# Values with v as 64-column weights, attention gate projected transposed, probabilities scaled ahead of their transpose

### What is the reference?

```python
u = rms_norm(h, norm_gain[layer])
z = jnp.einsum('bsd,de->bse', u, w_in[layer])
...
# dsa_attention, for each block of 128 queries
att = jnp.where(valid[:, None], att, -jnp.inf)
p = jax.nn.softmax(att, axis=-1)
out = jnp.einsum('bhqk,bqkhd->bqhd', p, vg.astype(jnp.float32))
...
y_a = y_a * jax.nn.silu(g_a)
...
y_r = y_r * jax.nn.silu(g_r)
mix = jnp.concatenate([y_a, y_r], axis=-1)
h = h + jnp.einsum('bse,ed->bsd', mix, w_out[layer])
```

### What does the change do?

The attention gate's chunk is projected ahead of the retention gate's, with the weights as the stationary operand, so that its result has gate columns on partitions and tokens along the row. Its scale by token is therefore a row: the four per-partition values are spread by GpSimd, turned by four transposes and kept as `half_rstd_row`. The probabilities are multiplied by the reciprocal of their sum by ScalarE before they are transposed. The value product takes v as stationary operand (64 columns) and the transposed probabilities as the streamed one, two heads to the two halves of the partitions, so that its result has the gate's layout. Blocks 0 and 1 of the result wait in `qT` for the gate. Only the retention's half of `mix` is transposed by TensorE. One search round is taken out of slots 16 and 17 each and comes in later slots; of a slot's rounds only the first stands ahead of the reciprocal.

```diff
-C_V, C_RQK, C_RV, C_RG, C_AG = 3, 4, 5, 6, 7
+C_V, C_RQK, C_RV, C_AG, C_RG = 3, 4, 5, 6, 7
...
-        n = min(4 if g <= 9 else 3 if g <= 17 else 2, ROUNDS * (MT - 1) - done)
+        n = min(4 if g <= 9 else 3 if g <= 15 else 2, ROUNDS * (MT - 1) - done)
...
+                    if c == C_AG:
+                        e = slice(m * P, (m + 1) * P)
+                        pe.matmul(o, hi[:, kk, e], xT_hi[:, k, :], start=first, stop=False)
+                        pe.matmul(o, lo[:, kk, e], xT_hi[:, k, :], start=False, stop=False)
+                        mm = pe.matmul(o, hi[:, kk, e], xT_lo[:, k, :], start=False, stop=last)
+                        continue
...
+            def turn_rstd():
+                pe.wait_ge(rstd_spread, 1)
+                pe.wait_ge(t_evac, 3 * MT)
+                pe.wait_ge(klo_done, MT)
+                for m in range(MT):
+                    mm = pe.transpose(mid_ps[:, m * P:(m + 1) * P], junk[:, m * P:(m + 1) * P], ident)
+                mm.then_inc(rstd_turned, 1)
...
             def values(s):
                 b, p = s // PAIRS, s % PAIRS
-                if p == 0 and b >= 1:
-                    pe.wait_ge(y_att_psum, b)
-                for hh in range(2):
-                    h = 2 * p + hh
-                    pe.wait_ge(pt_evac, 2 * s + hh + 1)
-                    for j in range(b + 1):
-                        mm = pe.matmul(att_ps[:, h * HD:(h + 1) * HD], probT[:, hh, j * P:(j + 1) * P],
-                                       v_att[:, j, h * HD:(h + 1) * HD], start=(j == 0), stop=(j == b))
+                if p == 0 and 1 <= b <= STASHED:
+                    pe.wait_ge(y_stashed, b)
+                elif p == 0 and b > STASHED:
+                    pe.wait_ge(att_mixed, b)
+                pe.wait_ge(pt_evac, 2 * s + 2)
+                for j in range(b + 1):
+                    for hh in range(2):
+                        h = 2 * p + hh
+                        mm = pe.matmul(att_ps[64 * hh:64 * hh + 64, p * P:(p + 1) * P], v_att[:, j, h * HD:(h + 1) * HD],
+                                       probT[:, hh, j * P:(j + 1) * P], start=(j == 0), stop=(j == b))
                 mm.then_inc(pv_done, 1)
             def transpose_probs(s):
...
-                    pe.wait_ge(exp_done, 2 * s + hh + 1)
+                    pe.wait_ge(p_scaled, 2 * s + hh + 1)
...
             def transpose_mix(m):
-                pe.wait_ge(att_mixed, m + 1)
                 pe.wait_ge(ret_mixed, m + 1)
                 pe.wait_ge(pt_evac, 2 * steps_before_mix(m))
-                for half in range(2):
-                    if m >= 1:
-                        pe.wait_ge(mixlo_done, 2 * (m - 1) + half + 1)
-                    for j in range(KH):
-                        e = (KH * half + j) * P
-                        mm = pe.transpose(trans_ps[half][:, j * P:(j + 1) * P], mix[:, m, e:e + P], ident)
-                    mm.then_inc(mixT_mm, 1)
+                if m >= 1:
+                    pe.wait_ge(ret_lo_done, m)
+                for j in range(KH):
+                    e = ATT_W + j * P
+                    mm = pe.transpose(trans_ps[1][:, j * P:(j + 1) * P], mix[:, m, e:e + P], ident)
+                mm.then_inc(mixT_mm, 1)
...
+            def scale_probs(s):
+                b = s // PAIRS
+                act.wait_ge(rden_done, s + 1)
+                for hh in range(2):
+                    pr = prob[:, hh, 0:cols(b)]
+                    act.activation(pr, pr, ACT.Copy, scale=rden[:, s % 2, hh:hh + 1]).then_inc(p_scaled, 1)
+
+            def stash_y(b):
+                act.wait_ge(pv_done, PAIRS * (b + 1))
+                act.wait_ge(q_lo_done, b + 1)
+                act.activation(qT[:, :, b * P:(b + 1) * P], att_ps[:, :].rearrange("p (a t) -> p a t", a=PAIRS),
+                               ACT.Copy).then_inc(y_stashed, 1)
...
+            def reciprocal(s):
+                b, p = s // PAIRS, s % PAIRS
+                dve.wait_ge(exp_done, 2 * s + 2)
+                if s >= 2:
+                    dve.wait_ge(p_scaled, 2 * (s - 1))
+                dve.reciprocal(rden[:, s % 2, :], den[:, b % 2, 2 * p:2 * p + 2]).then_inc(rden_done, 1)
...
                 if 0 <= g - ATT0 < STEPS:
                     masked_max(g - ATT0)
...
                 if block_split_at(g) is not None:
                     block_q_lo(block_split_at(g))
+                for r in rounds_at(g)[:1]:
+                    topk_round(r)
+                if 0 <= g - ATT0 < STEPS:
+                    reciprocal(g - ATT0)
...
-                for r in rounds_at(g):
+                for r in rounds_at(g)[1:]:
                     topk_round(r)
```

More of the change, by code:

```diff
@@ L36 @@
           ("ret_v", BASE + IDX_W + 2 * RH * RQK, RH * RV),
-          ("ret_gate", BASE + IDX_W + 2 * RH * RQK + RH * RV, RH * RV),
-          ("att_gate", 3 * ATT_W, ATT_W)]
+          ("att_gate", 3 * ATT_W, ATT_W),
+          ("ret_gate", BASE + IDX_W + 2 * RH * RQK + RH * RV, RH * RV)]
 NCH = len(CHUNKS)
@@ L57 @@
 STEPS = MT * PAIRS
-RET0 = MT * C_RG
+RET0 = MT * C_AG
+STASHED = 2
 TOPK0 = 6
@@ L213, in hymba_layer @@
         mix = sb("mix", [P, MT, 2 * ATT_W])
+        attT = mix[:, :, 0:ATT_W]
         first_in = [t[:, :, :].rearrange("p m c -> p (m c)") for t in (mix, x_h)]
@@ L226, in hymba_layer @@
         q_pad = sb("q_pad", [P, 2, 2, P])
+        half_rstd_row = sb("half_rstd_row", [P, SEQ])
         state = zt[:, :, :].rearrange("p n (a e) -> p n a e", a=2)
@@ L235, in hymba_layer @@
         den = small[:, 24:40].rearrange("p (b h) -> p b h", b=2)
-        rden, acoef = small[:, 40:48], small[:, 48:56]
+        rden = small[:, 40:44].rearrange("p (s h) -> p s h", s=2)
         ret_ms, ret_r, rcoef = small[:, 56:60], small[:, 60:64], small[:, 64:68]
@@ L276, in hymba_layer @@
             "klo_done q_hi_done q_rest_done q_lo_done qk_done max_done negmax_done exp_done")
-        pt_done, pt_evac, pv_done, att_step, y_att_psum, att_mixed = sems(
-            "pt_done pt_evac pv_done att_step y_att_psum att_mixed")
-        tanh_done, rgate_done, agate_psum = sems("tanh_done rgate_done agate_psum")
+        rden_done, p_scaled = sems("rden_done p_scaled")
+        pt_done, pt_evac, pv_done, y_stashed, att_mixed = sems(
+            "pt_done pt_evac pv_done y_stashed att_mixed")
+        tanh_done, rgate_done, az_done, agate_done = sems("tanh_done rgate_done az_done agate_done")
+        rstd_spread, rstd_turned, rstd_row_done = sems("rstd_spread rstd_turned rstd_row_done")
         q_pad_zeroed, q_padded = sems("q_pad_zeroed q_padded")
@@ L284, in hymba_layer @@
         ret_mm, ret_sq, ret_step, y_ret_psum, ret_mixed = sems("ret_mm ret_sq ret_step y_ret_psum ret_mixed")
-        mixT_mm, mixhi_done, mixlo_done = sems("mixT_mm mixhi_done mixlo_done")
+        mixT_mm, att_hi_done, att_lo_done, ret_hi_done, ret_lo_done = sems(
+            "mixT_mm att_hi_done att_lo_done ret_hi_done ret_lo_done")
         h_part, h_added, h_gained, h_sq, h_step, left_ready, right_ready, h_sq_last = sems(
@@ L428, in proj @@
                         pe.wait_ge(z_done, g - MT + 1)
-                    elif MT + 2 <= g < MT * C_RG + 2:
+                    elif MT + 2 <= g < MT * C_AG + 2:
                         pe.wait_ge(z_done, g - 1)
-                    elif MT * C_RG + 2 <= g < MT * C_AG + 2:
+                    elif MT * C_AG + 2 <= g < MT * C_RG + 2:
+                        pe.wait_ge(az_done, g - 2 - MT * C_AG + 1)
+                    elif MT * C_RG + 2 <= g < GROUPS + 2:
                         pe.wait_ge(rgate_done, g - 2 - MT * C_RG + 1)
-                    elif MT * C_AG + 2 <= g < GROUPS + 2:
-                        pe.wait_ge(agate_psum, g - 2 - MT * C_AG + 1)
                     elif g >= GROUPS + 2:
@@ L437, in proj @@
                     if g >= GROUPS:
-                        pe.wait_ge(mixlo_done, 2 * (m + 1))
+                        pe.wait_ge(att_lo_done, m + 1)
+                        pe.wait_ge(ret_lo_done, m + 1)
                 pe.wait_ge(wlo_done, u + 1)
@@ L461, in transpose_group @@
                     pe.wait_ge(t_evac, i)
+                if i == 3 * MT:
+                    pe.wait_ge(rstd_row_done, 1)
                 if 2 * MT < i <= 3 * MT:
@@ L508, in transpose_probs @@
                     for m in range(MT):
-                        if s == steps_before_mix(m):
-                            pe.wait_ge(mixlo_done, 2 * m + hh + 1)
+                        if hh and s == steps_before_mix(m):
+                            pe.wait_ge(ret_lo_done, m + 1)
                     for j in range(b + 1):
@@ L594, in _ @@
                     transpose_group(g - 2)
+                if g == ATT0 - 1:
+                    turn_rstd()
                 if MT + 2 <= g <= 2 * MT:
@@ L682, in project_out @@
                 else:
-                    i = g - MT * C_RG
+                    i = g - MT * C_AG
                     if i > MT:
-                        act.wait_ge(agate_psum, i - MT)
```

(125 more changed lines are left out.)

### What does the profiler show before the change?

The page is one execution under the profiler, slowest core; times in us unless marked ns, Lnnn a source line. Parts: engine busy times, 40 slices in busy tenths (PEclk is TensorE's granted clock), DMA queues, the critical chain, the costliest instruction groups (busy, mean ns, idle before and its releaser), DMA issues.

```text
span 287.8 us, 4402 instructions
## 1 busy us (share of the span) xinstructions
PE 280.0 (97%) x1506; PEld 239.7 (83%) x1506; DVE 201.7 (70%) x416; ACT 143.1 (50%) x305; POOL 66.1 (23%) x121
## 2 busy tenths in 40 slices
PE   8999999999999999999999999999999999999992
PEld 7998788888888788888888788888888888888891
DVE  3875879999999999999947545658734733763342
ACT  5887656526455224584357452583444563351230
POOL 1028822222200078766400102021020020000211
PEclk9999999999999999999999999999999999999997
DMA  7998404220422043052212220302200407311113
GB/s 268 410 365 336 147 3 146 73 68 8 146 74 75 20 146 110 18 146 75 75 48 98 75 73 0 122 26 74 76 0 2 146 0 260 107 36 36 75 78 142
DMA packets 13989, 30.10 MB, mean 105 GB/s; under 512 B 1168, under 2 KB 1680, under 8 KB 13968
## 3 DMA queue, kind: packets, MB, share of 16 engines
q1 hardware_dynamic: 13392, 29.04, 30.4%
q10 hardware_dynamic: 576, 0.79, 0.7%
HBM read 27.73 MB, written 2.10 MB: 104 GB/s over the span
## 4 chain that ended last, share of the span: by engine, by line
PE 65%; DVE 20%; issue 3%; POOL 1%; ACT 1%; POOLq 0%; DVEq 0%
PE bank L447 16%; PE bank L449 15%; PE bank L448 15%; PE bank L498 6%; DVE keys L1095 6%; DVE top L1093 5%; DVE w_lo L994 3%; PE bank L512 3%; DVE keys L1080 2%; PE bank L528 2%; PE bank L527 2%; DVE k_stack L1056 2%; PE bank L537 1%; PE bank L559 1%; PE bank L572 1%
## 5 line engine op out<-in xcount | busy, mean ns | idle before, releaser
L447 PE MATMUL bank<-w_hi,xT_hi 128*128 128x512 f32 (+1 forms) x296 | 116.5, 394 | 0.5 <-DVE w_lo L994 0.5
L449 PE MATMUL bank<-w_hi,xT_lo 128*128 128x512 f32 (+1 forms) x296 | 114.0, 385 | 0.0
L448 PE MATMUL bank<-w_lo,xT_hi 128*128 128x512 f32 (+1 forms) x296 | 113.8, 385 | 0.0
L447 PEld LDWEIGHTS bank<-w_hi,xT_hi 128*128 128x128 f32 x296 | 55.7, 188 | 11.6 <-DVE w_lo L994 1.2
L449 PEld LDWEIGHTS bank<-w_hi,xT_lo 128*128 128x128 f32 x296 | 55.6, 188 | 11.5
L448 PEld LDWEIGHTS bank<-w_lo,xT_hi 128*128 128x128 f32 x296 | 55.8, 188 | 9.8
L994 DVE TENSOR_TENSOR w_lo<-w_raw,w_hi 128x1024 fp32r<-128x1024 f32 x36 | 45.1, 1273 | 13.9 <-ACT w_hi L629 13.6
L629 ACT ACTIVATE w_hi<-w_raw 128x1024 fp32r<-128x1024 f32 x36 | 37.5, 1055 | 5.2 <-PE bank L449 3.4
L749 ACT ACTIVATE work<-work,small 128x128 f32<-128x128 f32 (+3 forms) x32 | 17.7, 555 | 31.8 <-DVE small L1118 31.7
L1093 DVE MAX8 top<-keys 128x8 f32<-128x256 f32 (+2 forms) x48 | 26.9, 560 | 1.3
L932 POOL TENSOR_TENSOR th<-zt,tab 128x64 f32<-128x64 f32 (+1 forms) x24 | 12.6, 523 | 60.0 <-ACT zt L678 56.4
(11 more groups left out here) (130 smaller groups left out, 370.9 us busy)
## 6 DMA issues: line engine op xcount, KB each, us to landing
w_raw<-in_w_in SPq DMA_DIRECT2D x28, 512.0 KB, 4.2
w_raw<-in_w_out SPq DMA_DIRECT2D x8, 512.0 KB, 3.7
retT<-in_x SPq DMA_DIRECT2D x8, 256.0 KB, 3.8
x_h<-in_first SPq DMA_DIRECT2D x2, 836.0 KB, 8.1
out<-x_h SPq DMA_DIRECT2D x4, 320.0 KB, 2.5
mix<-in_first SPq DMA_DIRECT2D x3, 418.0 KB, 5.2
v_ret<-in_x SPq DMA_DIRECT2D x2, 512.0 KB, 11.5
v_att<-in_x SPq DMA_DIRECT2D x2, 512.0 KB, 5.8
```

The lines of the kernel that those rows point to most:

```text
L447: pe.matmul(o, xh, hi[:, kk, c0:c0 + w], start=first, stop=False)
L448: pe.matmul(o, xh, lo[:, kk, c0:c0 + w], start=False, stop=False)
L449: mm = pe.matmul(o, xl, hi[:, kk, c0:c0 + w], start=False, stop=last)
```

### What were the times without the change?

| | |
|---|---|
| median of 3 runs | 289.85 us (289.65 to 290.09) |
| the profiled execution's own time | 289.56 us |
| its span in the profile | 287.8 us |
| PE busy | 280.0 us (97%) |
| DVE busy | 201.7 us (70%) |
| ACT busy | 143.1 us (50%) |
| POOL busy | 66.1 us (23%) |

### Did it help?

The kernel now needs 0.96% more time.

The changed kernel takes 292.66 us (292.41 to 293.16, five runs) against 289.85 us (289.51 to 290.12) for the kernel before on the same chip: ratio 1.0096, 95% interval 1.0082 to 1.0111. It is slower by 2.8 us. The prediction was 283.9 us with a range of 282.3 to 286.3.

What follows compares the result with a forecast made beforehand. The prediction took TensorE issuing in order as the bound: 289.85 - 5.2 (value products) - 1.7 (transposes of mix) + 1.0 (first-step wait) = about 283.9 us, range 282.3 to 286.3.

Steps and rivals of the forecast that it cites:

- The scaling of the probabilities: First attention step: the transposes now also wait for reciprocal and scaling; the first slips to about 108.7, a 1 us wait.
- a whole projection of over 5 us covers the chain: Attention steps after the first: fewer search rounds and a projection hide the latency; at most another few tenths at query-block changes.
- ScalarE's busy share (50%): ScalarE gets about 14 us of scaling but is busy half the time; the prediction said what matters is latency.
- all its savings count in full: TensorE issuing in order bounds the kernel, so what leaves its stream comes off the time unless a new wait arises.
- The values: 160 value products on TensorE, eight in 0.59 us instead of 0.84: about 5 us saved, up to 5.4; 5.2 in the sum.
- The transposes of mix: Half of the 32 transposes of mix on TensorE go: 16 x 0.109 = 1.7 us saved.
- The four transposes of rstd: Turning the row of rstd adds 0.44 us on TensorE, ahead of its 0.51 us wait, which should hide them.
- The strongest way to the other side: Reciprocal late in most of 16 steps, about 0.5 us each, value products still 105 ns: near 291 us; slower given 0.03.

### Why was the prediction wrong?

**The main cause.** The scaling of the probabilities, with the reciprocal that it waits for, costs 5.0 us: the changed kernel takes 292.66 us, and 287.68 us with these two left out. It was forecast at 1.0 us. More than half of that is its place in ScalarE's in-order stream: with the same scaling moved behind the next slot's weight splits the kernel took 289.88 us, 2.8 us less. Where the change put it, the next weight splits, VectorE's low parts of the weights, the low part of mix and the retention's normalisation all came later, and TensorE ran into them. The profile lists six waits of TensorE there, 6.8 us of idle time, in a stretch where the kernel before had none.

**The step that failed.** The prediction said that a whole projection of over 5 us covers the chain from the scores to the scaled probabilities, so that apart from 1 us in the first step only a few tenths would be added. It followed the new step only to its direct reader, the transposes. That part was nearly right: the direct wait was 0.81 us in the first step (1.2 us with the second transpose), and where the query block first changes, 0.35 us, together 1.6 us. The prediction put at nothing what stands behind the new step on the same engine: between the kernel with the scaling and the one without it, 3.4 us of TensorE's waiting is for something else than the scaled probabilities. The prediction looked at ScalarE's busy share (50%) and took it that 14 us more don't matter there. The share says nothing about when an engine that works in order gets to its next task; there it had to stand through the exponentials, the handshake with VectorE and the scaling before it could split the weights.

**What it did not look at.** VectorE's order was changed as well. The output of the third query block frees the PSUM bank of the values, and it was put behind the retention output, which waits 2.76 us for other engines. With that order turned round the kernel took 291.48 us, 1.2 us less. The prediction did not price this wait. With both orders changed it took 289.15 us, 3.5 us less.

**The slack that was taken for granted.** TensorE was saturated, and the prediction let all its savings count in full. But the other engines were not far behind: even without scaling there are four waits, 2.9 us in all, that the kernel before does not have. The test from the other side: with the scaling and its order of search rounds added, the kernel before took 292.17 us, 2.5 us more, half of what the step costs in the changed kernel. And with the value products put back to their old form the changed kernel took 294.48 us, only 1.8 us more, with 1.7 us less of listed waits. So TensorE's saving and the new latency are not two terms of a sum. The reading that fits these runs is that the first uses up the slack in which the second would have hidden; the kernels compared also differ in VectorE's order, and no run separates the two.

**The terms that held.** The values were sized from the retention's key-value product at 5.2 us; they saved 5.8 (17.0 to 11.2 us; for one product 92 ns in runs of four down to 64 in runs of sixteen, instead of 98 to 108). The transposes of mix were worth 1.7 us, as said. The four transposes of rstd did not show: the first attention slot ended at 101.95 us instead of 102.10.

**A term that was left out.** Going from 128-column weights to 64-column ones and back costs about 0.13 us per slot, some 2.1 us: 0.32 us instead of 0.24 from the last projection matmul to the first value product, and 0.42 us instead of 0.36 for four transposes behind. The Trainium skill, TensorEngine Tiling (Array Packing), section Tiling Modes, Key Properties, says that a change of the tiling mode drains the engine. The trace agrees in kind: within a run of value products the starts are 55 ns apart, and from the last one to the next instruction it is 203 ns. The page gives no duration to compare with these. Net of the 2.1 us, the new form is worth 3.7 us and not 5.8.

**The sum with the measured terms.** 289.85 - 5.8 (values) - 1.7 (mix) + 2.1 (change of form) + 8.5 (waits, read from start to start; 6.8 as listed) = about 292.9, against 292.66 measured. The strongest way to the other side, at 291 us, had the direction but the wrong mechanism: it laid the waits on VectorE's search rounds and query splits, and doubted the speed of the new form.

**What stays open.** The waits that are left without scaling, above all 1.44 us for the low part of mix at the end of the overlapped stretch, were not taken apart. On VectorE two steps that wait for transfers stand just ahead of it: the residual for 4.00 us and the final gain for 0.84 us in the changed kernel. No run moved them.

### What carries over to other kernels?

When a step is added to an engine that works in order, list what stands behind it in that engine's program and who waits for that, not only who reads the new result; a busy share of 50% doesn't answer this. Put a step that waits for another engine behind the work that others need and that is already ready: moving the scaling behind the weight splits was worth 2.8 us here with no work removed. When the bounding engine is made faster, look how close the others were behind it before counting the saving in full.

### What was not expected of the hardware?

Value products with 64-column weights that alternate between the two halves of the output partitions take 68 ns each in a run of twelve, although they stream 128 columns; with 128-column weights and 64 streamed columns they take 107 ns. Runs of 4, 8, 12 and 16 take 0.37, 0.59, 0.81 and 1.02 us in the new form and 0.39, 0.84, 1.29 and 1.73 us in the old one, so one more product costs 55 ns instead of 112, and each run of the new form carries about 0.15 us that does not depend on its length. Transposes with 128-column weights and 128 streamed columns are 109 ns apart. So what counted was the width of the weights and the alternation together, and no run here separates the two. The switch between the forms is not free: about 0.08 us going in, 0.05 us in the transposes behind, and besides them the 0.15 us at the end of each run, which the 68 ns hold already.
